# Where the modulation dots of a macaron transformer layer stand: four per up round and the rest in the down stage

## The chip, the cores and the metric

The kernel runs on the eight cores of one Trainium2 chip. Each core computes the first half of the layer for all 512 tokens and its own 64 tokens of the second half. The metric is the device time of the slowest core in microseconds (us), the median of several executions.

## The reference

A decoder layer for x of 512 tokens by 1024 features, with a conditioning vector c:

```python
mod = silu(c) @ w_ada + b_ada                  # 9 x 1024 values
sh1, sc1, gt1, sh2, sc2, gt2, sh3, sc3, gt3 = split(mod, 9)
n1 = modulate(rmsnorm(h, g_ffn1), sh1, sc1)
h  = h + 0.5 * gt1 * ((silu(n1 @ w1) * (n1 @ w3)) @ w2)        # D_FF = 2816
n  = modulate(rmsnorm(h, g_mix), sh2, sc2)
...                                                            # two gated token mixers, w_out
h  = h + gt2 * mixed
n3 = modulate(rmsnorm(h, g_ffn2), sh3, sc3)
h  = h + 0.5 * gt3 * ((silu(n3 @ w1') * (n3 @ w3')) @ w2')
```

w_ada is 1024 by 9216 in float32, 36 MB, and is read once, for one vector-matrix product.

## The kernel before, in words

All is float32. A weight product is made from three matmuls on rounded parts (float32r): high part times high, high times low, low times high (mm3, lines 1045 to 1048). So each weight unit needs a high part (w_hi, a copy on ScalarE, hi1, line 500) and a low part (w_lo, raw minus w_hi, on VectorE, lo1, line 748).

**Modulation.** The first 16 of the 72 blocks of 128 values of mod (shift and scale of the first block) are made at the start. The other 56 (ADA_TILES) are dots: one 128 x 1024 tile of w_ada (512 KB, ada_rest) times the broadcast silu(c), with an accumulated sum, one VectorE instruction each (dot, line 708). The tiles pass through a ring of two (ada_ring). GpSimd issues them (lines 414 to 417): tile t waits until t-1 dots are done (ada_sum), so that slot t % 2 is free. Nothing else stands on GpSimd's queue until the 56 are issued.

**Up stage.** Weight units 0 to 21, 1 MB each, two per round i of 11 (UP_PAIRS): an even one from w1, an odd one from w3. Units live in two buffers (raw, w_hi, w_lo), even and odd. Rounds 0 and 1 come out of the start. From round 2 on TensorE does 48 matmuls of the even unit, then 48 of the odd one (lines 1115 to 1124); before each it waits for that unit's low half (lo_done). ScalarE applies SiLU to the two w1 tiles, makes the high half of the next even unit behind the first of them, copies the two products as high parts of mid, and makes the high half of the next odd unit (lines 507 to 521). A high half of unit u waits until unit u-2 is used up (used, line 286). VectorE, in its order (lines 775 to 798), does per round: two dots; low half of the next even unit (2i+2); two dots; the two multiplications with the w3 tiles (line 789), which wait for TensorE; the two low parts of mid (line 792); low half of the next odd unit (2i+3); and the remaining two or three dots. The 56 dots are spread over rounds 2 to 10 as 6, 6, 6, 6, 7, 6, 6, 6, 7.

**Down stage.** Units 22 to 32 (w2), 1 MB each, in the same two buffers, 48 matmuls each (lines 1132 to 1143; the last two in halves of the tokens, lines 1161 to 1177). Low half 22 is made in round 10; low half 23 stands behind the last dots of round 10 (line 799); then the modulation sum (line 802) and four small coefficient instructions (lines 805 to 808), then low halves 24 to 32 (lines 809 to 810), then the residuals (line 816).

**Loads.** SyncE issues the weight loads in one order (lines 358 to 369): the load of unit u waits for the low half of unit u-2; from unit 25 on each is followed by one load of the second half's stream into its own ring, which waits until one more down unit is finished (down_units).

Of the kernel before, what the change touches and what calls it, by code (L numbers as in the profile page):

```python
# [27 lines left out]
KD = D // P  # L28
# [17 lines left out]
UP_PAIRS = KF // 2  # L46
UNITS1 = 3 * UP_PAIRS
# [30 lines left out]


ADA_TILES = 7 * KD  # L80
ADA_UPTO = [ADA_TILES * i // (UP_PAIRS - 2) for i in range(UP_PAIRS - 1)]
ADA_ROUNDS = [range(0)] * 2 + [range(ADA_UPTO[i], ADA_UPTO[i + 1]) for i in range(UP_PAIRS - 2)]

W2_ORDER = [4, 5, 6, 0, 1, 2, 3, 7]
Z_BANKS = (1, 2, 5, 6)
# [10 lines left out]
def layer_kernel(nc, columns, xT, ada_head, ada_rest, first_up, up1, down1, xw, gate_bias, stream, out):  # L96
    ctx = ExitStack()
    with ctx:
        place = [16640]

        def sb(name, shape, dt=F32, at=None):
            n = 1
            for v in shape[1:]:
                n *= v
            n *= 2 if dt == BF16 else 4
            off = place[0] if at is None else at
            if at is None:
                place[0] += -(-n // 32) * 32
            assert off + n <= 229344, (name, off + n)
            return nc.alloc_sbuf_tensor_at(name, shape, dt, offset=off)  # L110

        def sem(name):
            return ctx.enter_context(nc.semaphore(name))
# [10 lines left out]
        mod = sb("mod", [P, 9 * KD])  # L124
# [31 lines left out]
        ada_ring = sb("ada_ring", [P, 2, D])  # L156
# [84 lines left out]
        ada_in = [sem(f"ada_in{r}") for r in range(2)]  # L241
        ada_sum, mod_done, coef = sem("ada_sum"), sem("mod_done"), sem("coef")
# [49 lines left out]
        def splits_upto(u):  # L292

            return KD + u - 3
# [168 lines left out]
        def _(act):  # L463
# [140 lines left out]
            for n, (own, _) in enumerate(HALVES):  # L604
                a.activation(qi2[own, :, n * OWN:(n + 1) * OWN], ps[own, 3, 0:NT * OWN].rearrange("p (t q) -> p t q", q=OWN),
                             ACT.Copy).then_inc(qi_hi_done, 1)
# [8 lines left out]
            for n, (own, _) in enumerate(HALVES):  # L615
                a.activation(qsb[own, :, n * OWN:(n + 1) * OWN],
                             ps[own, 3, NT * OWN:2 * NT * OWN].rearrange("p (t q) -> p t q", q=OWN),
                             ACT.Copy, scale=HD ** -0.5).then_inc(qsb_done, 1)
# [15 lines left out]
            for n, (own, _) in enumerate(HALVES):  # L634
                a.activation(qd2[own, :, n * OWN:(n + 1) * OWN], ps[own, 3, 0:NT * OWN].rearrange("p (t q) -> p t q", q=OWN),
                             ACT.Copy, scale=cols[own, C_GQ:C_GQ + 1]).then_inc(qd_hi_done, 1)
# [68 lines left out]
        def _(dve):  # L705
            v = nc.vector

            def dot(w, sum_at, done):

                v.scalar_tensor_tensor(out=w, in0=w, scalar=1.0, in1=sc[:], op0=ALU.mult, op1=ALU.mult,  # L710
                                       accum_out=sum_at).then_inc(done, 1)
# [36 lines left out]
            def lo1(u):  # L748
                dve.wait_ge(hi_done, splits_upto(u))
                v.tensor_tensor(w_lo[u % 2][:], raw[u % 2][:], w_hi[u % 2][:].bitcast(F32), ALU.subtract).then_inc(lo_done, 1)  # L750
# [21 lines left out]
                first_n_lo(m)  # L772
            lo1(4)

            for i in range(UP_PAIRS):
                def ada(tiles):
                    for t in tiles:
                        dve.wait_ge(ada_in[t % 2], 16 * (t // 2 + 1))
                        at = 2 * KD + t
                        dot(ada_ring[:, t % 2, :], mod[:, at:at + 1], ada_sum)  # L780

                ada(ADA_ROUNDS[i][:2])
                if i >= 2:
                    lo1(2 * i + 2)
                ada(ADA_ROUNDS[i][2:4])
                for t in range(2):
                    dve.wait_ge(w3_tiles, 2 * i + t + 1)
                    dve.wait_ge(silu_done, 2 * i + t + 1)
                    v.tensor_tensor(nt[:, t, :], nt[:, t, :], ps[:, 4 * (i % 2) + 2 + t, :], ALU.mult).then_inc(mul_done, 1)  # L789
                for t in range(2):  # L790
                    dve.wait_ge(mid_hi_done, 2 * i + t + 1)
                    v.tensor_tensor(mid[:, 2 * i + t, 1, :], nt[:, t, :], mid[:, 2 * i + t, 0, :].bitcast(F32),
                                    ALU.subtract).then_inc(mid_lo_done, 1)
                if i == 0:
                    lo1(5)
                elif 2 <= i < UP_PAIRS - 1:
                    lo1(2 * i + 3)
                ada(ADA_ROUNDS[i][4:])
            lo1(2 * UP_PAIRS + 1)

            dve.wait_ge(ada_sum, ADA_TILES)
            v.tensor_tensor(mod[:, 2 * KD:], mod[:, 2 * KD:], cols[:, C_BADA + 2 * KD:C_BADA + 9 * KD], ALU.add).then_inc(mod_done, 1)
# [3 lines left out]
                                       in1=cols[:, C_G + 8 * q:C_G + 8 * q + 8], op0=ALU.add, op1=ALU.mult).then_inc(coef, 1)  # L806
            v.tensor_scalar(half_gate[:, 0, :], mod[:, 16:24], 0.5, None, ALU.mult).then_inc(coef, 1)
            v.tensor_scalar(half_gate[:, 1, :], mod[:, 64:72], 0.5, None, ALU.mult).then_inc(coef, 1)
            for u in range(2 * UP_PAIRS + 2, UNITS1):
                lo1(u)  # L810


            def residual(o, th):
                m, tok = W2_ORDER[o], half_tokens(th)
                dve.wait_ge(down_tiles, KD * th + o + 1)
                v.scalar_tensor_tensor(out=h[:, m, tok], in0=ps[:, m, tok], scalar=half_gate[:, 0, m:m + 1],
                                       in1=h[:, m, tok], op0=ALU.mult, op1=ALU.add).then_inc(h1, 1)
# [710 lines left out]
```

## Time and profile before

| | us |
|---|---|
| median of 3 runs | 629.11 |
| lowest and highest of them | 628.85 and 678.81 |
| the profiled execution, its own time | 629.97 |
| its span on the slowest core (core 5) | 628.4 |
| TensorE busy / VectorE busy, core 5 | 575.0 / 306.8 |

The span runs from a core's first to its last instruction; 1.57 us of the profiled execution lie outside it. The profile shows that one execution. PE is TensorE's matmul side, DVE VectorE, ACT ScalarE, POOL GpSimd, SP SyncE; the ending q marks an engine's sequencer or queue. Matmuls are pipelined: one that takes 0.39 us starts 0.2267 us after the one before.

### The profile page before, as it was taken

Reading aid. Unit: us, or ns where it says so; the run is one execution under the profiler, and the core shown is the slowest. Engines: PE = TensorE matmul, PEld = TensorE weight load, DVE = VectorE, ACT = ScalarE, POOL = GpSimd, SP = SyncE. Lnnn points to the kernel's source line nnn. Section 1 sums busy time; section 2 is a strip of 40 time slices with the busy share of each in tenths; the row PEclk is TensorE's granted clock in tenths of the full one; section 3 lists DMA queues with packets and bytes.
Section 4 is the critical chain, followed back from the end, with each engine's and each line's share of the span. In section 5 each row is a group of like instructions: output and inputs, shape, how many; then the busy total and the mean of one; then the engine's idle time right before and its main releaser. Section 6 shows DMA issues by size and latency. Waiting matters only on the chain.

```text
span 628.4 us, 8473 instructions; the slowest of 8 cores (618.7 to 628.4 us)
## 1 busy us (share of the span) xinstructions
PE 575.0 (91%) x3123; PEld 456.0 (73%) x3123; DVE 306.8 (49%) x480; ACT 172.3 (27%) x233; POOL 78.3 (12%) x105
## 2 busy tenths in 40 slices
PE   2699999999899699997799999989999999689985
PEld 2688888878687588885688888979778976466621
DVE  3499764656656458556321221587268851311101
ACT  4433533113123032233021212454442432210000
POOL 2000010111111111111000000639620000000000
PEclk9999999999899899999799999989999999989999
DMA  8994566757657576756466563110773599999995
GB/s 231 334 336 173 135 199 184 204 181 241 234 169 252 193 253 210 275 185 234 187 195 207 170 213 96 57 69 5 250 283 123 192 305 339 342 339 343 335 327 220
DMA packets 24376, 138.52 MB, mean 220 GB/s; under 512 B 2832, under 2 KB 3088, under 8 KB 12048
## 3 DMA queue, kind: packets, MB, share of 16 engines
q1 hardware_dynamic: 16272, 108.62, 51.9%
q0 software_dynamic: 8064, 29.36, 14.2%
q8 instruction: 25, 0.41, 0.3%
q14 instruction: 15, 0.12, 0.1%
HBM read 137.71 MB, written 0.26 MB: 220 GB/s over the span
## 4 chain that ended last, share of the span: by engine, by line
PE 48%; DMA 29%; DVE 9%; issue 8%; SPq 3%; ACT 2%; DVEq 0%; POOLq 0%; ACTq 0%
DMA ada_ring<-ada_rest 22%; PE ps L1232 9%; PE ps L1046 7%; PE ps L1048 7%; PE ps L1047 7%; DMA ring<-stream 5%; DVE ada_ring L710 5%; SPq L339 3%; PE ps L1102 2%; PE ps L1103 2%; PE ps L1107 2%; PE ps L1187 2%; PE ps L1188 2%; PE ps L1189 2%; DMA h<-xT 2%
## 5 line engine op out<-in xcount | busy, mean ns | idle before, releaser
L1046 PE MATMUL ps<-n_hi,w_hi 128*128 128x512 f32 x312 | 123.4, 395 | 9.1 <-DVE w_lo L750 9.1
L1047 PE MATMUL ps<-n_lo,w_hi 128*128 128x512 f32 x312 | 122.8, 394 | 0.0
L1048 PE MATMUL ps<-n_hi,w_lo 128*128 128x512 f32 x296 | 116.2, 392 | 0.0
L750 DVE TENSOR_TENSOR w_lo<-raw,w_hi 128x2048 fp32r<-128x2048 f32 x29 | 66.4, 2290 | 88.6 <-ACT w_hi L503 88.6
L710 DVE SCALAR_TENSOR_TENSOR ada_ring<-ada_ring,sc 128x1024 f32<-128x1024 f32 x56 | 67.7, 1223 | 72.1 <-DMA ada_ring<-ada_rest 71.6
L1046 PE MATMUL ps<-mid,w_hi 128*128 128x512 f32 (+1 forms) x208 | 75.2, 362 | 7.1 <-DVE w_lo L750 7.1
L503 ACT ACTIVATE w_hi<-raw 128x2048 fp32r<-128x2048 f32 x29 | 55.4, 1912 | 84.5 <-PE ps L1048 84.2
L1046 PEld LDWEIGHTS ps<-n_hi,w_hi 128*128 128x128 f32 x312 | 59.2, 190 | 23.8 <-issue 11.4
L1047 PE MATMUL ps<-mid,w_hi 128*128 128x512 f32 (+1 forms) x208 | 74.8, 359 | 0.0
L1048 PE MATMUL ps<-mid,w_lo 128*128 128x512 f32 (+1 forms) x208 | 74.6, 359 | 0.0
L1047 PEld LDWEIGHTS ps<-n_lo,w_hi 128*128 128x128 f32 x312 | 59.4, 191 | 12.1
L1048 PEld LDWEIGHTS ps<-n_hi,w_lo 128*128 128x128 f32 x296 | 56.4, 191 | 11.9
L417 POOL DMA_DIRECT2D ada_ring<-ada_rest x56 | 29.8, 532 | 259.5 <-DVE ada_ring L710 197.7
L1046 PEld LDWEIGHTS ps<-mid,w_hi 128*128 128x128 f32 x208 | 39.7, 191 | 13.6 <-issue 7.9
L517 ACT ACTIVATE mid<-nt 128x512 fp32r<-128x512 f32 x22 | 13.6, 633 | 128.8 <-DVE nt L789 128.8
L1232 PE MATMUL ps<-ring,own_n 128*64 128x256 f32 x352 | 41.7, 391 | 2.8 <-DVE own_n L1024 2.8
L1048 PEld LDWEIGHTS ps<-mid,w_lo 128*128 128x128 f32 x208 | 39.7, 191 | 5.8
L1047 PEld LDWEIGHTS ps<-mid,w_hi 128*128 128x128 f32 x208 | 39.7, 191 | 5.8
L1232 PEld LDWEIGHTS ps<-ring,own_n 128*64 128x64 f32 x352 | 25.4, 140 | 14.9 <-issue 3.9
L1188 PE MATMUL ps<-ring_lo,n_hi 128*128 128x256 f32 (+1 forms) x96 | 28.0, 292 | 0.0
L1232 PE MATMUL ps<-ring,mid_own 128*64 128x512 f32 x88 | 20.9, 601 | 6.3 <-DMA ring<-stream 6.3
L1232 PE MATMUL ps<-ring,n_own 128*64 128x256 f32 x224 | 26.1, 382 | 0.0
(246 smaller groups left out, 733.3 us busy)
## 6 DMA issues: line engine op xcount, KB each, us to landing
ring<-stream SPq DMA_DIRECT2D x59, 1024.0 KB, 17.5
ada_ring<-ada_rest POOLq DMA_DIRECT2D x56, 512.0 KB, 5.3
raw<-up SPq DMA_DIRECT2D x18, 1024.0 KB, 6.5
raw<-down SPq DMA_DIRECT2D x11, 1024.0 KB, 5.3
slab<-ada_head SPq DMA_DIRECT2D x8, 1024.0 KB, 22.4
first_raw<-first_up SPq DMA_DIRECT2D x8, 512.0 KB, 19.8
h<-xT SPq DMA_DIRECT2D x4, 512.0 KB, 11.1
ring<-xw SPq DMA_DIRECT2D x1, 800.0 KB, 8.2
```

What stands on the lines that cost most here:

```text
L339: sp_q.dma_start(ring[slot][:], stream[v - 1]).then_inc(ring_in[slot], 16)
L417: pool.dma_start(ada_ring[:, t % 2, :], ada_rest[t]).then_inc(ada_in[t % 2], 16)
L503: a.activation(w_hi[u % 2][:], raw[u % 2][:], ACT.Copy).then_inc(hi_done, 1)
L517: a.activation(mid[:, 2 * i + t, 0, :], nt[:, t, :], ACT.Copy).then_inc(mid_hi_done, 1)
L710: v.scalar_tensor_tensor(out=w, in0=w, scalar=1.0, in1=sc[:], op0=ALU.mult, op1=ALU.mult, accum_out=sum_at).then_inc(done, 1)
L750: v.tensor_tensor(w_lo[u % 2][:], raw[u % 2][:], w_hi[u % 2][:].bitcast(F32), ALU.subtract).then_inc(lo_done, 1)
L1046: pe.matmul(dst, whi, xhi, start=first, stop=False, skip_group_check=True)
L1047: pe.matmul(dst, whi, xlo, start=False, stop=False, skip_group_check=True)
L1048: return pe.matmul(dst, wlo, xhi, start=False, stop=last, skip_group_check=True)
L1102: pe.matmul(dst, whi, n_hi[:, k, :], start=k == 0, stop=False, skip_group_check=True)
L1188: pe.matmul(dst, n_hi[:, k, tok], w[1], start=False, stop=False, skip_group_check=True)
L1232: ins = pe.matmul(dst[c * OWN:(c + 1) * OWN], x, w[c], start=first, stop=last, skip_group_check=True)
```

## The change

VectorE's order is changed, nothing else. Each round from 2 to 10 has four dots: two ahead of the even low half, one behind it, and one between the two multiplications; none behind the odd low half. The 20 dots left stand in the down stage in groups of 3, 3, 3, 3, 3, 3 and 2: the first group ahead of low half 23, each further one behind low half 22+j. The modulation sum and the coefficients move behind low half 32.

```diff
-ADA_UPTO = [ADA_TILES * i // (UP_PAIRS - 2) for i in range(UP_PAIRS - 1)]
-ADA_ROUNDS = [range(0)] * 2 + [range(ADA_UPTO[i], ADA_UPTO[i + 1]) for i in range(UP_PAIRS - 2)]
+ADA_UP = 4
+ADA_ROUNDS = [range(0)] * 2 + [range(ADA_UP * i, ADA_UP * (i + 1)) for i in range(UP_PAIRS - 2)]
+ADA_LEFT = range(ADA_UP * (UP_PAIRS - 2), ADA_TILES)
+ADA_DOWN = [ADA_LEFT[3 * j:3 * j + 3] for j in range(UP_PAIRS)]
...
                 ada(ADA_ROUNDS[i][:2])
                 if i >= 2:
                     lo1(2 * i + 2)
-                ada(ADA_ROUNDS[i][2:4])
+                ada(ADA_ROUNDS[i][2:3])
                 for t in range(2):
                     dve.wait_ge(w3_tiles, 2 * i + t + 1)
                     dve.wait_ge(silu_done, 2 * i + t + 1)
                     v.tensor_tensor(nt[:, t, :], nt[:, t, :], ps[:, 4 * (i % 2) + 2 + t, :], ALU.mult).then_inc(mul_done, 1)
+                    if t == 0:
+                        ada(ADA_ROUNDS[i][3:])
...
-                ada(ADA_ROUNDS[i][4:])
-            lo1(2 * UP_PAIRS + 1)
+            for j in range(UP_PAIRS):
+                if j:
+                    lo1(2 * UP_PAIRS + j)
+                ada(ADA_DOWN[j])
...
-            for u in range(2 * UP_PAIRS + 2, UNITS1):
-                lo1(u)
```

## Rows read from the trace of the kernel before

**Rows 1.** Spans and mean granted TensorE clock of two cores

```profile
core 3: 624.8 us, clock 0.964
core 5: 628.4 us, clock 0.978
```

**Rows 2.** Core 5's chain by engine; TensorE's waits (total, times, longest), 66 to 400 us

```profile
PE 48%; DMA 29%; DVE 9%; issue 8%; SPq 3%; ACT 2%; DVEq 0%; POOLq 0%; ACTq 0%
...
PE ps L1046 <- DVE w_lo L750: 16.2, 6, 5.8
```

**Rows 3.** Windows, core 5: width, busy PE, PEld, DVE, ACT, POOL, clock, DMA share, GB/s

```profile
74.00:269.00 195.00, 185.87 (x801) 151.88 (x801) 114.82 (x146) 52.42 (x53) 24.81 (x47) 0.98 0.67 217
269.00:293.00 24.00, 22.67 (x100) 18.50 (x99) 14.52 (x19) 6.03 (x6) 3.17 (x6) 1.00 0.62 220
293.00:317.00 24.00, 18.21 (x74) 14.65 (x73) 8.54 (x14) 3.83 (x2) 0.53 (x1) 0.86 0.44 161
303.00:391.00 88.00, 88.00 (x387) 72.84 (x385) 17.54 (x8) 13.51 (x8) 0.00 (x0) 0.99 0.57 189
502.00:589.00 87.00, 79.51 (x667) 53.21 (x665) 23.56 (x54) 18.64 (x38) 0.00 (x0) 0.96 0.99 335
```

**Rows 4.** Timeline of TensorE, core 5: matmuls behind an idle stretch (in brackets)

```profile
165.33 0.72 PE L1046 MATMUL ps<-n_hi,w_hi 128*128 128x512 f32 x1 [2.27 <-DVE w_lo L750]
...
216.50 0.69 PE L1046 MATMUL ps<-n_hi,w_hi 128*128 128x512 f32 x1 [5.08 <-DVE w_lo L750]
...
284.99 0.47 PE L1046 MATMUL ps<-mid,w_hi 128*128 128x512 f32 x1 [1.33 <-DVE w_lo L750]
...
301.93 0.76 PE L1046 MATMUL ps<-mid,w_hi 128*128 128x512 f32 x1 [5.79 <-DVE w_lo L750]
```

**Rows 5.** Timeline of ScalarE, core 5: SiLU (L512) and hi copies (L503)

```profile
84.33 0.60 ACT L512 ACTIVATE nt<-ps 128x512 f32<-128x512 f32 x1 [4.02 <-PE ps L1048]
...
272.25 0.60 ACT L512 ACTIVATE nt<-ps 128x512 f32<-128x512 f32 x1 [3.27 <-PE ps L1048]
...
296.23 1.91 ACT L503 ACTIVATE w_hi<-raw 128x2048 fp32r<-128x2048 f32 x1 [3.68 <-PE ps L1048]
314.75 1.92 ACT L503 ACTIVATE w_hi<-raw 128x2048 fp32r<-128x2048 f32 x1 [16.61 <-PE ps L1048]
325.62 1.92 ACT L503 ACTIVATE w_hi<-raw 128x2048 fp32r<-128x2048 f32 x1 [8.96 <-PE ps L1048]
```

**Rows 6.** Timeline of ScalarE, core 3: SiLU of round 2 and last hi copy

```profile
86.61 0.60 ACT L512 ACTIVATE nt<-ps 128x512 f32<-128x512 f32 x1 [4.02 <-PE ps L1048]
...
387.56 1.91 ACT L503 ACTIVATE w_hi<-raw 128x2048 fp32r<-128x2048 f32 x1 [8.96 <-PE ps L1048]
```

**Rows 7.** Timeline of VectorE, core 5: end of round 2, last dot, first residual

```profile
95.92 0.69 DVE L789 TENSOR_TENSOR nt<-nt,ps 128x512 f32<-128x512 f32 x1 [3.76 <-PE ps L1048]
...
97.43 0.69 DVE L792 TENSOR_TENSOR mid<-nt,mid 128x512 fp32r<-128x512 f32 x1 [0.23 <-ACT mid L517]
...
298.23 1.22 DVE L710 SCALAR_TENSOR_TENSOR ada_ring<-ada_ring,sc 128x1024 f32<-128x1024 f32 x1 [2.78 <-DMA ada_ring<-ada_rest]
...
299.38 2.29 DVE L750 TENSOR_TENSOR w_lo<-raw,w_hi 128x2048 fp32r<-128x2048 f32 x1
...
397.40 0.48 DVE L816 SCALAR_TENSOR_TENSOR h<-ps,half_gate,h 128x256 f32<-128x256 f32 x1 [2.19 <-PE ps L1048]
```

**Rows 8.** Modulation tiles: all 56 landings, two issued at 273 us, last issue

```profile
DMA to landing us min/median/max: 3.7/5.3/8.5
...
ada_ring<-ada_rest POOLq DMA_DIRECT2D x2, 512.0 KB, 6.9
...
294.48 0.53 POOL L417 DMA_DIRECT2D ada_ring<-ada_rest  x1 [4.57 <-DVE ada_ring L710]
```

**Rows 9.** DMA queues over the span: packets, MB, share of 16 engines

```profile
q1 hardware_dynamic: 16272, 108.62, 51.9%
q0 software_dynamic: 8064, 29.36, 14.2%
```

More of the change, by code:

```diff
@@ L773, in _, with ada @@
             lo1(4)
-            for i in range(UP_PAIRS):
[L776 to L780, printed above, removed]
+            def ada(tiles):
+                for t in tiles:
+                    dve.wait_ge(ada_in[t % 2], 16 * (t // 2 + 1))
+                    at = 2 * KD + t
+                    dot(ada_ring[:, t % 2, :], mod[:, at:at + 1], ada_sum)
+            for i in range(UP_PAIRS):
                 ada(ADA_ROUNDS[i][:2])
```

## The prediction

> **What bounds the kernel now.** I read the cores' spans first: core 5 ends last at 628.4 us, core 3 at 624.8 us [rows 1]. Then the waits of TensorE: in the up and down stages it has one releaser only, the low half of a weight unit (w_lo, line 750), 16.2 us in six waits; the chain of waits gives PE 48% of the span and DMA 29%, the latter mostly tiles of the modulation matrix in the ring of two [rows 2]. TensorE never waits for a weight transfer there. Then the windows: in the rounds the DMA share is 0.67 at 217 GB/s, in the steady down stage 0.57 at 189 GB/s, and from 502 to 589 us, where the second half of the layer streams its weights, 0.99 at 335 GB/s [rows 3]. So the DMA engines have room in the up stage, less than one might think in the down stage, and none at the end.
>
> The timeline of TensorE shows where the 16.2 us lie: at boundaries between weight units, 2.27 and 5.08 us in the up stage, 1.33 us at the first down unit, 5.79 us at the second [rows 4]; two small ones make up the rest. An idle stretch costs more than itself. The starts of the SiLU activations are 21.76 us apart when nothing is late (96 matmuls of 0.2267 us, start to start), and a down unit takes 10.88 us (48 of them): hi copies at 314.75 and 325.62 us [rows 5]. From the SiLU of round 2 (84.33) to that of round 10 (272.25) are 187.92 us, eight rounds want 174.08: 13.84 us lost. From there to the hi copy at 296.23 are 23.98 us where 99 matmuls want 22.2: 1.8 lost. From 296.23 to 314.75 are 18.52 where 10.88 do: 7.64 lost [rows 5]. Sum **23.3 us on core 5** for 16.2 us of idle. The surplus is restart (about 0.4 each) and clock: in the stretch with the 5.79 us hole the granted clock is 0.86, part of it at the 1.2 GHz level, while the stretch around the 1.33 us hole stays at 1.00, all at 2.4 GHz [rows 3, 4].
>
> Why is w_lo late? VectorE is not short of time, it waits in order for ring tiles. Between the odd low half of a round and the even one stand four dots (two of this round, two of the next). Two find their tiles landed, two need tiles issued only after the first two freed the slots, 6.9 us to land beside a weight load [rows 8]. Before the second down unit it is the dot at 298.23, whose tile was issued at 294.48; the low half follows at 299.38 [rows 7, 8], TensorE restarts at 301.93 [rows 4].
>
> **The up rounds after the change.** Between odd and even low half stand two dots. Let T be a round's start. The SiLU comes at T+10.5, the hi copy of the next even unit behind it takes 1.9 us until about T+13.1, the even low half 2.2 us until T+15.4 (VectorE's 2.29 us rows start 2.2 us apart from what follows them); the third dot ends near T+16.6, the first multiplication follows, the fourth dot ends near T+18.4. Tiles for the next round's first two dots are thus issued by T+17.2 and T+19.0. They are wanted when the odd low half is done, 5.9 us into the next round: last multiplication at 95.92, 0.34 after the round's end, last mid low half ending 98.13 [rows 7], then copy and split until about T+27.7. That leaves 10.5 and 8.7 us for a landing whose worst row is 8.5 and median 5.3 [rows 8]. The two tiles for the third and fourth dot have 7.7 and 8.4 us, and if late they delay a multiplication that has the rest of the round. So all up-stage holes and the one of the first down unit go: 13.84 + 1.8 = **-15.6 us**. The fourth dot now sits between the multiplications; 1.15 us lies in a 5.4 us hole (tile 0 of w3 is ready three quarters through the round), cover enough. Uncovered it would shift the odd low half, which has 5 us before its half-round.
>
> **The second down unit.** Let R be the end of the last round. Here the change leaves three dots ahead of low half 23. VectorE finishes the mid halves at R+2.55 [rows 7]; dots 36 and 37 end at R+3.7 and R+4.85; tile 38 is issued at R+4.3 (dot end to issue 0.6) and lands after 3.7 (alone) to 5.3 (median) [rows 8]; I take 4.5, as no weight load is under way then. Dot 38 runs R+8.9 to 10.05, the low half to R+12.3, TensorE starts at R+12.55 instead of R+10.88. Loss 1.7, with restart **1.8 us** in place of 7.64 (bounds 0.9 and 3.5, the latter with 1.7 of clock). So -5.8.
>
> **Down units 2 to 6, the new cost.** Each now needs three dots and a low half per 10.88 us. A ring slot turns over in dot 1.15 + end to issue 0.6 + landing L + wake 0.09; two slots, three dots: cycle = 1.5 x (1.84 + L). Even at L = 5.4. The trace of before has no dots in this stage, so L is bounded: 3.7 (alone) and 8.5 (worst of 56) [rows 8]. What a tile meets here: the stream load and the down load, 2 x 1.05 MB per unit, are 189 GB/s [rows 3]; three tiles of 0.52 MB add 145, together some 335 GB/s, just what the saturated stretch moves at share 0.99 [rows 3]. So tiles nearly always have company, but not two loads starting with them. I take L = 6.0, between the median 5.3 and the 6.9 of a pair issued with a load. Cycle 11.76, late by 0.9, with restart 1.0 per unit. Five units (the seventh group has two dots and fits): **+5.0 us**; bounds 0 (L up to 5.4) and, at L = 8.5, a cycle of 15.5, late by 4.6, with 0.3 restart and 1.7 of clock 6.6 each, +33.
>
> The Trainium skill (DMA: Bandwidth & Descriptors, "Queues, rings and completion order") says that a DMA engine serves its queues in turn, a packet each. Here packets differ: queue 1 moved 108.62 MB in 16272, 6.7 KB each, queue 0 29.36 MB in 8064, 3.6 KB [rows 9]. By turns of packets the tiles would get 35% of some 340 GB/s when both are busy, 119 GB/s: 4.4 us of transfer in place of 1.5, L = 3.7 + 2.9 = 6.6, cycle 12.7, 2.1 lost per unit and 10.5 in place of 5.0. The 6.9 of the contested pair lies near that, the median 5.3 does not; it is rival C.
>
> **Covered at nothing.** The same 56 tile issues stand on GpSimd's queue with nothing behind them until the mixer. The modulation sum and the four coefficient instructions (0.7 us) move behind low half 32; VectorE then idles 2.19 us before the first residual [rows 7], and without that cover they would cost their 0.7. SyncE's loads hang on low halves and on finished down units: a low half done later issues the load two units ahead later, with over 8 us in hand. The stream loads take part in the contention but are first wanted after the stage.
>
> **Sum.** Core 5: 628.4 - 23.3 + 1.8 + 5.0 = 611.9. It is not the last then. Core 3: from its SiLU of round 2 (86.61) to its last hi copy (387.56) 300.95 us [rows 6], where 8 x 21.76 + 22.2 + 8 x 10.88 = 283.3 do: it loses 17.7 and would be at 607.1 with no hole; 607.1 + 6.8 = 613.9. The profiled execution took 629.97, 1.57 over its span, and 0.86 over the median 629.11. So 613.9 + 1.57 - 0.86 = 614.6, said as **615 us**.
>
> **Rivals.**
> A, the forecast: 615. Chance 0.48.
> B, no loss after the second down unit, L at most 5.4: 607.1 + 1.8 + 0.7 = 610. For it: median 5.3, and ring loads may yield. Against: share 0.57 before the tiles are added [rows 3]. 0.2.
> C, tiles share by packet, L = 6.6 to 6.9: 10.5 to 14 us in the five units, 620 to 623. For it: packet sizes and the 6.9 [rows 8, 9]. 0.2.
> D, saturation with the clock, the one that ends slower: from L = 6.9 on each unit is late by 2.3 us or more, which in the up stage was enough for the lower clock (2.27 cost 4.3 in all), so 4.3 per unit, and the gain is nearly used up: 607.1 + 0.7 + 5 x 4.3 + 3.5 = 632.8. At L = 8.5 it is 607.1 + 0.7 + 33 + 3.5 = 644. For it: demand equals the saturated rate. Against: the worst landing is a rarity, and a late unit lowers the demand. 0.07.
> E, the holes go but the end does not follow, since the last stretch is a stream at share 0.99: 628 or so. For it: that share [rows 3]. Against: the stream loads wait for slots that the chain of TensorE frees, and the 391 to 502 us stretch before was light. 0.05.
>
> **Numbers.** Range 608.5 to 624: B's low end with some play, C inside, D and E outside. A measurement of this kernel tells about 2% (12.6 us) from no change, that is below 616.5. B and two thirds of A are below: faster 0.54; rest of A, C, E and part of D within: 0.42; slower 0.04.
>
> **What would show it.** No idle of TensorE before w_lo in the up rounds; a hole of about 1.5 us at the second down unit; holes of 0.5 to 1.2 us at units 2 to 6 with landings near 6.0 there, none later; the DMA share above 0.9 in those units; granted clock 1.00 throughout them. Landings above 6.6, or a clock below 1 in the down stage, would prove me wrong towards C or D; no holes there towards B; an end that keeps its time, E.

## The result and the profile after

The kernel after takes 631.66 us (median of nine executions, lowest 628.93), the kernel before, on the same chip, 628.70 (nine, lowest 625.92). The ratio is 1.0062, 95% interval 1.0031 to 1.0092: no gain, and if anything 4 us lost. One execution of each kernel took far longer (700.19 us, with a granted clock of 0.80 to 0.82 on the cores of one die, and 678.81), and the ratio leaves such executions out. The forecast of 615 us (608.5 to 624) was wrong; the time is that of rival D (632.8), which had a chance of 0.07. The profiled execution after took 631.26 us.

Spans and mean granted TensorE clock of two cores after:

```profile
core 5: 619.3 us, clock 0.969
core 7: 629.7 us, clock 0.953
```

The slowest core is another one: core 5 [rows 1] has come down from 628.4 to 619.3, core 7 ends last. So core 7 is the one to read. Its page has the chain of waits, shares of the span by engine:

```profile
PE 71%; DMA 18%; DVE 5%; issue 3%; ACT 2%; SPq 1%; DVEq 0%; ACTq 0%; POOLq 0%
...
L1048 PE MATMUL ps<-n_hi,w_hi 128*128 128x512 f32 x312 | 121.5, 389 | 0.0
...
L1048 PE MATMUL ps<-mid,w_hi 128*128 128x512 f32 (+1 forms) x208 | 78.3, 376 | 14.5 <-DVE w_lo L752 14.5
```

The last figure of a group is the idle time ahead of it. The up stage (n_hi) has none left; the down stage (mid) has 14.5 us, where core 5 had 16.2 in both together before [rows 2]. TensorE's waits for low halves are six on every core, 12.1 us in all on core 2 to 19.5 on core 4, and none of them before 270 us. Before, cores 0 to 7 waited 10.6 to 16.2 us in the up and down stages together. Where core 7's lie, in TensorE's timeline:

```profile
283.64 0.47 PE L1048 MATMUL ps<-mid,w_hi 128*128 128x512 f32 x1 [1.12 <-DVE w_lo L752]
298.35 0.77 PE L1048 MATMUL ps<-mid,w_hi 128*128 128x512 f32 x1 [3.54 <-DVE w_lo L752]
313.70 0.47 PE L1048 MATMUL ps<-mid,w_hi 128*128 128x512 f32 x1 [2.78 <-DVE w_lo L752]
329.37 0.77 PE L1048 MATMUL ps<-mid,w_hi 128*128 128x512 f32 x1 [2.91 <-DVE w_lo L752]
344.74 0.47 PE L1048 MATMUL ps<-mid,w_hi 128*128 128x512 f32 x1 [1.32 <-DVE w_lo L752]
358.76 0.47 PE L1048 MATMUL ps<-mid,w_hi 128*128 128x512 f32 x1 [2.86 <-DVE w_lo L752]
```

The rounds are whole, the first down unit too. The second down unit (283.64) waits 1.12 us (0.41 to 2.28 on the eight cores), where 5.79 stood [rows 4]. Then every unit up to the seventh waits. What it costs is read from ScalarE's timeline (SiLU of round 2, then the hi copies, each released when a down unit ends):

```profile
86.16 0.60 ACT L514 ACTIVATE nt<-ps 128x512 f32<-128x512 f32 x1 [4.02 <-PE ps L1050]
...
282.62 1.91 ACT L505 ACTIVATE w_hi<-raw 128x2048 fp32r<-128x2048 f32 x1 [7.58 <-PE ps L1050]
294.91 1.91 ACT L505 ACTIVATE w_hi<-raw 128x2048 fp32r<-128x2048 f32 x1 [10.37 <-PE ps L1050]
311.02 1.91 ACT L505 ACTIVATE w_hi<-raw 128x2048 fp32r<-128x2048 f32 x1 [14.20 <-PE ps L1050]
...
371.62 1.92 ACT L505 ACTIVATE w_hi<-raw 128x2048 fp32r<-128x2048 f32 x1 [13.71 <-PE ps L1050]
```

From 86.16 to 282.62 are 196.46 us, and eight rounds of 21.76 and 99 matmuls of 0.2267 want 196.5: nothing is lost, where core 5 lost 15.4 before (the forecast has 22.2 us for the 99 matmuls, which take 22.4, and so 15.6). The second down unit takes 12.29 instead of 10.88: 1.4 lost (forecast 1.8). The next five take 371.62 - 294.91 = 76.71 where 54.4 would do: **22.3 us lost, 4.5 per unit** (forecast 5.0 in all; D said 4.3 per unit). Of these 13.4 are idle, 8.9 are restart and clock. From 371.62 on each unit takes 10.88 again.

Windows, core 7 (the columns of [rows 3]):

```profile
74.00:269.00 195.00, 195.00 (x862) 161.49 (x862) 108.35 (x129) 56.92 (x58) 18.70 (x36) 1.00 0.57 192
...
285.00:362.00 77.00, 63.60 (x245) 50.38 (x244) 29.83 (x36) 9.55 (x5) 7.92 (x15) 0.89 0.70 248
...
328.00:343.00 15.00, 13.63 (x47) 11.04 (x48) 5.45 (x8) 0.47 (x1) 1.23 (x3) 0.77 0.65 246
343.00:357.00 14.00, 11.58 (x50) 8.93 (x48) 5.79 (x8) 2.92 (x2) 1.56 (x4) 1.00 0.69 262
```

In the late units (285 to 362) the granted clock is 0.89 in the mean, with part of it at 1.2 GHz: 0.77 around the hole of 2.91 us, 1.00 (all 2.4 GHz) around that of 1.32. And the DMA engines are busy to 0.70, at 248 GB/s, not to the 335 that I had added up. So the stage is not saturated as a whole. What makes the tiles late has to be looked for inside a unit.

VectorE's timeline shows one turn of it, core 7:

```profile
310.01 1.23 DVE L712 SCALAR_TENSOR_TENSOR ada_ring<-ada_ring,sc 128x1024 f32<-128x1024 f32 x1 [7.27 <-DMA ada_ring<-ada_rest]
...
311.16 2.29 DVE L752 TENSOR_TENSOR w_lo<-raw,w_hi 128x2048 fp32r<-128x2048 f32 x1
313.36 1.22 DVE L712 SCALAR_TENSOR_TENSOR ada_ring<-ada_ring,sc 128x1024 f32<-128x1024 f32 x1
...
316.91 1.23 DVE L712 SCALAR_TENSOR_TENSOR ada_ring<-ada_ring,sc 128x1024 f32<-128x1024 f32 x1 [2.32 <-DMA ada_ring<-ada_rest]
...
325.68 1.23 DVE L712 SCALAR_TENSOR_TENSOR ada_ring<-ada_ring,sc 128x1024 f32<-128x1024 f32 x1 [7.53 <-DMA ada_ring<-ada_rest]
```

The tiles issued beside it, in GpSimd's timeline:

```profile
311.80 0.53 POOL L419 DMA_DIRECT2D ada_ring<-ada_rest  x1 [7.98 <-DVE ada_ring L712]
315.15 0.53 POOL L419 DMA_DIRECT2D ada_ring<-ada_rest  x1 [2.82 <-DVE ada_ring L712]
318.70 0.53 POOL L419 DMA_DIRECT2D ada_ring<-ada_rest  x1 [3.03 <-DVE ada_ring L712]
```

and the loads, in SyncE's:

```profile
313.52 0.33 SPq L365 DMA_DIRECT2D raw<-down  x1
313.94 0.38 SPq L341 DMA_DIRECT2D ring<-stream  x1
```

The low half ends at 313.45. It releases TensorE (313.70) and the next weight load (313.52), and behind that load in SyncE's order stands the stream load, whose own wait (the unit finished at 311) is over by then: 313.94. The dot behind the low half frees a slot, and its tile is issued at 315.15. So three transfers, 2.6 MB, start within 1.6 us. The tile issued at 311.80, 1.7 us ahead of the two loads, is used at 316.91, 5.1 us later; the one issued at 315.15 is used at 325.68, 10.5 us later. That one is the loop: dot 1.15, low half 2.20, dot 1.15, to the issue 0.64, then 10.5 make the 15.67 us from 310.01 to 325.68. It is even with a unit of 10.88 at a landing of 5.7. The transfers then all end together, and the engines stand still until the next late low half starts three more. The view of transfers for core 7, 290 to 345 us (the first two lines are busy share in tenths and GB/s in 40 slices; below, the median to landing):

```profile
DMA  8996002999799950019989999700079999993000
GB/s 278 383 419 250 6 0 63 402 316 298 212 357 402 414 223 0 0 24 360 325 238 268 304 411 405 322 12 0 0 223 372 352 375 384 423 399 140 12 0 0
...
ada_ring<-ada_rest POOLq DMA_DIRECT2D x10, 512.0 KB, 7.7
```

Full for some 11 us, empty for 3 to 4, and again: the transfers are bunched by the very wait that they cause. Inside a bunch the engines are full: in the one from 313 to 326 us two loads and three tiles, 3.7 MB, pass at 238 to 411 GB/s. So the long landing fits transfers that share full engines inside the bunch, although the mean share of the stage is 0.70. Over core 7's 56 tiles the landings are 4.1 to 10.4 us with a median of 6.2, where core 5's were 3.7, 5.3 and 8.5 before [rows 8].

### The profile page after: what moved, and what is told of

Its sections match the earlier page's. It is cut to its first block, busy times and chain, and to the rows that moved or that the text cites. A ratio compares the mean times of both kernels' runs of the same rounds, so it can differ in the third digit from the quotient of the medians.

```text
span 629.7 us, 8473 instructions; the slowest of 8 cores (616.7 to 629.7 us)
## 1 busy us (share of the span) xinstructions
PE 579.7 (92%) x3123; PEld 459.7 (73%) x3123; DVE 309.4 (49%) x480; ACT 172.3 (27%) x233; POOL 78.3 (12%) x105
## 4 chain that ended last, share of the span: by engine, by line
PE 71%; DMA 18%; DVE 5%; issue 3%; ACT 2%; SPq 1%; DVEq 0%; ACTq 0%; POOLq 0%
PE ps L1048 14%; PE ps L1050 14%; PE ps L1049 14%; PE ps L1234 11%; DMA ada_ring<-ada_rest 11%; DMA ring<-stream 5%; PE ps L1104 2%; PE ps L1105 2%; PE ps L1109 2%; PE ps L1189 2%; PE ps L1191 2%; PE ps L1190 2%; DVE ada_ring L712 2%; DMA h<-xT 2%; PE ps L1065 1%
## 5 line engine op out<-in xcount | busy, mean ns | idle before, releaser
L1048 PE MATMUL ps<-n_hi,w_hi 128*128 128x512 f32 x312 | 121.5, 389 | 0.0
L1049 PE MATMUL ps<-n_lo,w_hi 128*128 128x512 f32 x312 | 121.4, 389 | 0.0
L1048 PE MATMUL ps<-mid,w_hi 128*128 128x512 f32 (+1 forms) x208 | 78.3, 376 | 14.5 <-DVE w_lo L752 14.5
L1049 PE MATMUL ps<-mid,w_hi 128*128 128x512 f32 (+1 forms) x208 | 77.0, 370 | 0.0
L1050 PE MATMUL ps<-mid,w_lo 128*128 128x512 f32 (+1 forms) x208 | 76.8, 369 | 0.0
L1050 PEld LDWEIGHTS ps<-n_hi,w_lo 128*128 128x128 f32 x296 | 55.6, 188 | 11.5
L1048 PEld LDWEIGHTS ps<-mid,w_hi 128*128 128x128 f32 x208 | 41.0, 197 | 23.0 <-issue 16.9
L1050 PEld LDWEIGHTS ps<-mid,w_lo 128*128 128x128 f32 x208 | 41.1, 198 | 6.5
L1234 PE MATMUL ps<-ring,own_n 128*64 128x256 f32 x352 | 43.3, 402 | 2.8 <-DVE own_n L1026 2.8
L1049 PEld LDWEIGHTS ps<-mid,w_hi 128*128 128x128 f32 x208 | 41.3, 199 | 6.3
L1234 PEld LDWEIGHTS ps<-ring,own_n 128*64 128x64 f32 x352 | 26.3, 144 | 15.7 <-issue 5.2
L791 DVE TENSOR_TENSOR nt<-nt,ps 128x512 f32<-128x512 f32 x22 | 15.0, 687 | 33.8 <-PE ps L1050 32.5
L514 ACT ACTIVATE nt<-ps 128x512 f32<-128x512 f32 x22 | 12.8, 588 | 61.4 <-PE ps L1050 61.3
## 6 DMA issues: line engine op xcount, KB each, us to landing
h<-xT SPq DMA_DIRECT2D x4, 512.0 KB, 11.7
ring<-xw SPq DMA_DIRECT2D x1, 800.0 KB, 10.5
```

What stands on the lines that cost most here:

```text
L514: a.activation(nt[:, t, :], ps[:, 4 * (i % 2) + t, :], ACT.Silu).then_inc(silu_done, 1)
L1048: pe.matmul(dst, whi, xhi, start=first, stop=False, skip_group_check=True)
L1049: pe.matmul(dst, whi, xlo, start=False, stop=False, skip_group_check=True)
L1050: return pe.matmul(dst, wlo, xhi, start=False, stop=last, skip_group_check=True)
L1234: ins = pe.matmul(dst[c * OWN:(c + 1) * OWN], x, w[c], start=first, stop=last, skip_group_check=True)
```

## The experiments

Theory: two slots and three dots per unit, with a landing lengthened by the bunch, make the low halves late; each late unit also pays in clock. Rivals: VectorE's own work or order; the bytes (a saturated stage); the turns of packets between the queues; an end that doesn't follow. The first four kernels shared a chip with the kernel before (630.61 us, 628.44 to 632.14). The kernel after was not run again on this chip or on the two that follow; where a time is set against its 631.66, that was measured elsewhere, beside 628.70 for the kernel before.

**floor.** Leaves out the last 20 dots and their tiles; the 20 blocks of mod that they make are zero. What the up stage's gain is worth by itself.

```diff
-ADA_DOWN = [ADA_LEFT[3 * j:3 * j + 3] for j in range(UP_PAIRS)]
+ADA_DOWN = [range(0)] * UP_PAIRS
+ADA_DONE = ADA_UP * (UP_PAIRS - 2)
...
+            v.memset(mod[:, 2 * KD + ADA_DONE:], 0.0).then_inc(slope_done, 1)
```

> Leaves out the last 20 dots and their 20 tiles (those values of mod are zero), all else as in the changed kernel. Every theory: no idle of TensorE ahead of w_lo in up rounds or down units. If the end follows the stage one for one, the slowest core falls to 601 to 608 us of span and the time to 603 to 610. If the end were held by the stream of the second half, the time would stay near 625 to 630. This is the time that no placing of the 20 dots can beat by much.

Measured 613.80 us, ratio 0.9684 (0.9641 to 0.9727); the profiled execution 608.95, spans 599.8 to 607.4. The window of its core 7 that answers to 285:362 above:

```profile
285.00:362.00 77.00, 77.00 (x341) 63.75 (x340) 16.89 (x8) 13.42 (x7) 0.00 (x0) 1.00 0.55 193
```

No idle, clock 1.00, 341 matmuls where the kernel after does 245. Without any hole the time is 16.8 us below the kernel before, and the end follows the stages: E falls. What a kernel without holes gains is lost again by the 20 dots. The time itself is 3.8 us above the 603 to 610 expected; two_each and ring4 below also have the waits that were expected and times above the range, by 3.2 and 1.7 us (see the end of the next section).

**two_each.** Two dots per down unit over ten units, not three over seven. Same bytes, same ring; only the rate is lower.

```diff
-ADA_DOWN = [ADA_LEFT[3 * j:3 * j + 3] for j in range(UP_PAIRS)]
+ADA_DOWN = [ADA_LEFT[2 * j:2 * j + 2] for j in range(UP_PAIRS)]
```

> Two dots behind each of ten down low halves instead of three behind six. Theory 1 (ring of two slots: with three dots the third always waits for a tile that was issued together with the down load and the stream load that the late low half itself released): with two dots per unit both tiles have a whole unit to land, so no holes at the down units, total loss below 1 us per core, time 606 to 611. Theory 2 (the DMA engines are full: 335 GB/s wanted): now 289 GB/s are wanted for ten units, so holes shrink but stay where company is there, 0.3 to 1 us per unit, time 612 to 618.

Measured **614.21 us**, ratio 0.9734 (0.9716 to 0.9752): faster than the kernel before, and as good as leaving the dots out. Windows of core 7, and as the last line one of core 5:

```profile
285.00:362.00 77.00, 77.00 (x342) 63.77 (x341) 33.60 (x37) 13.42 (x7) 7.39 (x14) 1.00 0.94 301
...
502.00:589.00 87.00, 77.34 (x619) 46.73 (x616) 16.79 (x42) 12.46 (x25) 0.00 (x0) 0.96 0.99 340
...
502.00:589.00 87.00, 80.24 (x574) 48.74 (x573) 16.79 (x42) 11.29 (x24) 0.00 (x0) 0.79 1.00 337
```

Core 7's tiles, in the view of transfers from 269 to 362 us:

```profile
ada_ring<-ada_rest POOLq DMA_DIRECT2D x18, 512.0 KB, 7.8
```

DMA share 0.94 at 301 GB/s, landings of 7.8 us in the median, as long as in the late units of the kernel after (7.7), and not one wait for a low half on any core. So neither a busy stage nor a landing of that length makes a hole by itself. The longest landings are shorter than in the kernel after: 8.4 to 9.4 us over the eight cores, against 9.5 to 11.5. With two dots a slot turns once per unit, 1.84 + L, which is even at a landing of 9.0. SyncE's loads also stay apart, since the low half is done well before the boundary at which the stream load goes (SyncE's timeline):

```profile
314.12 0.33 SPq L341 DMA_DIRECT2D ring<-stream  x1
318.52 0.33 SPq L365 DMA_DIRECT2D raw<-down  x1
```

4.4 us between them, where they were 0.42 apart after.

**ring4.** Three dots per unit as in the kernel after, but from tile 38 on four slots (in the space of n_lo, free by then).

```diff
+ADA_DEEP = ADA_UP * (UP_PAIRS - 2) + 2
...
+        ada_deep = sb("ada_deep", [P, 4, D], at=n_lo_at)
...
+                if t == ADA_DEEP:
+                    pool.wait_ge(w3_tiles, KF)
...
+                elif t >= ADA_DEEP + 4:
+                    pool.wait_ge(ada_sum, t - 3)
```

> Three dots per unit as in the changed kernel, but from tile 38 on the tiles go to four slots in the space of n_lo, which is free once the last up matmul is done. Bytes per down unit are unchanged. Theory 1 (two slots): the tiles run ahead, low halves 24 to 28 are in time, holes below 0.5 us, time 608 to 613. Theory 2 (engines full): the tiles come no faster, holes of 1 to 3 us per unit stay, time 622 to 630.

Measured 614.69 us (613.94 to 617.76). Window of core 6:

```profile
269.00:303.00 34.00, 34.00 (x152) 28.16 (x151) 21.01 (x27) 6.96 (x5) 6.33 (x12) 1.00 0.96 304
```

The engines carry more than in the late units of the kernel after (share 0.96, 304 GB/s), TensorE never stops on core 6, and on the worst core it waits 0.7 us in all for low halves in this stage. That the bytes are too many falls; that the ring of two is too shallow for three dots per unit is shown.

**stream_late.** The kernel after with the stream loads beside the late units moved: none until unit 29, then two per unit. It takes one of the three transfers out of the bunch.

```diff
-                v = u - 2 * UP_PAIRS - 3
+                v = 2 * (u - 2 * UP_PAIRS - 7)
...
+                    load(v + 1)
```

> As the changed kernel, but the stream loads of the second half start at unit 29, two per unit, when the dots are done. A tile then has only the 1 MB down load beside it. Theory 1: landings fall from a mean near 6.9 us to 5 to 6, the cycle to about 11 to 12 us, holes to 0 to 1 us without the lower clock, time 611 to 618. Theory 2: 241 GB/s wanted, engines not full, holes gone too, time 608 to 612. If the price of the change were VectorE's work or order alone, holes would stay at 2 to 4 us and the time near 631.

Measured 622.27 us, ratio 0.9885 (0.9837 to 0.9933). TensorE's timeline, its slowest core 4:

```profile
295.29 0.47 PE L1049 MATMUL ps<-mid,w_hi 128*128 128x512 f32 x1 [1.85 <-DVE w_lo L753]
308.06 0.47 PE L1049 MATMUL ps<-mid,w_hi 128*128 128x512 f32 x1 [1.61 <-DVE w_lo L753]
319.71 0.47 PE L1049 MATMUL ps<-mid,w_hi 128*128 128x512 f32 x1 [0.49 <-DVE w_lo L753]
332.48 0.47 PE L1049 MATMUL ps<-mid,w_hi 128*128 128x512 f32 x1 [1.61 <-DVE w_lo L753]
348.25 0.76 PE L1049 MATMUL ps<-mid,w_hi 128*128 128x512 f32 x1 [4.62 <-DVE w_lo L753]
```

and its windows:

```profile
280.00:343.00 63.00, 55.79 (x241) 44.66 (x240) 27.66 (x33) 9.57 (x5) 7.91 (x15) 1.00 0.66 214
343.00:362.00 19.00, 14.38 (x53) 11.40 (x52) 8.11 (x8) 2.08 (x2) 0.53 (x1) 0.82 0.92 305
```

The expected 611 to 618 us was missed by 4.3. The median landing from 280 to 335 us is 5.6 us, the holes shrink to 0.5 to 1.9, and under them the clock stays at 1.00. The one unit that meets the doubled stream loads (348.25) waits 4.62 and falls to 0.82. My formula, 1.5 x (1.84 + L), gives at 5.6 a cycle of 11.2; measured are 37.19 us for the three turns from 295.29 to 332.48, 12.4 each. So a tile's company sets the landing, as the theory says, and the formula is too kind by 1.2 us. That this is because the three landings differ and the loop takes the longest is how I read it.

The next four shared another chip, whose granted clock was lower: the kernel before took 661.17 us there (641.59 to 682.27). Their times stand against that one only, and none has an interval; what follows rests on the traces and not on these times.

**dry_dots.** The 20 dots stay where they are and in the order they have, but read what lies in the ring; no tile is loaded for them, so their 20 blocks of mod are other values.

```diff
+ADA_LOADED = ADA_UP * (UP_PAIRS - 2)
...
-            for t in range(ADA_TILES):
+            for t in range(ADA_LOADED):
...
-                    dve.wait_ge(ada_in[t % 2], 16 * (t // 2 + 1))
+                    if t < ADA_LOADED:
+                        dve.wait_ge(ada_in[t % 2], 16 * (t // 2 + 1))
+                    else:
+                        dve.wait_ge(ada_sum, t)
```

> The last 20 dots stand where the changed kernel has them, but their tiles are not loaded: they multiply again what stands in the ring (20 values of mod are not the layer's). If VectorE's own 3 x 1.15 us per unit or the order of its queue made the holes, they stay at 2 to 4 us. If the landings made them, none is left at down units 2 to 6, nor at unit 1, and the spans are those of the kernel without the 20 dots, 600 to 613 us.

Measured 632.19 us. From its page, and the window of its core 3:

```profile
L1052 PE MATMUL ps<-mid,w_hi 128*128 128x512 f32 (+1 forms) x208 | 74.3, 357 | 0.0
...
285.00:362.00 77.00, 77.00 (x341) 63.76 (x340) 32.93 (x36) 13.43 (x7) 0.00 (x0) 1.00 0.55 192
```

No wait for a low half on any core, and in this window every core has the clock at 1.00, so the comparison with the kernel after holds there. Cores 2 and 3, whose clock was 1.00 in the rounds as well, end at 607.6 and 603.9 us, within the 599.8 to 607.4 of floor; the others had 0.81 in the first rounds and end at 627.7 to 630.3. VectorE's work and its order fall as the cause: it is the wait for the tiles.

**half_packets.** The Trainium skill (DMA: Bandwidth & Descriptors, "Queues, rings and completion order") has each DMA engine serve its queues in turn, a packet each; rival C rested on it. Here the down loads and the first stream loads go as two loads of 4 KB per partition each, so that their packets are no larger than the tiles' 4 KB. The cut shows the down loads.

```diff
...
-                    sp_q.dma_start(raw[u % 2][:].rearrange("p (k n) -> p k n", n=D),
-                                   down1[u - 2 * UP_PAIRS]).then_inc(raw_in[u % 2], 16)
+                    for k in range(2):
+                        sp_q.dma_start(raw[u % 2][:, k * D:(k + 1) * D],
+                                       down1[u - 2 * UP_PAIRS, :, k, :]).then_inc(raw_in[u % 2], 16)
```

> As the changed kernel, but every 1 MB down load and the stream loads 1 to 8 are two loads of 4 KB per partition instead of one of 8 KB, the size of the tiles' own rows. If a DMA engine serves queues by turns of packets, a tile beside them gets half instead of a third: the landing of about 10 us behind a down load and a stream load falls to 7 to 8.5, the loss over units 2 to 6 from 17 to 23 us to 8 to 15, time 620 to 626. If the share does not go by packet, landings stay near 10 and the time near 631, or a little above for the extra issues.

Measured 670.99 us. The packets of its core 6 from 290 to 350 us, in the view of transfers:

```profile
DMA packets 3577, 13.30 MB, mean 222 GB/s; under 512 B 408, under 2 KB 408, under 8 KB 3574
```

The landings of its 56 tiles, in the view of the ring's tiles:

```profile
DMA to landing us min/median/max: 3.7/6.6/12.1
```

Its waits for low halves (total, times, longest):

```profile
PE ps L1055 <- DVE w_lo L759: 17.0, 6, 5.1
```

All but 3 packets are now under 8 KB, and the landings are no shorter: the longest are 10.5 to 12.1 us over the eight cores, after 9.5 to 11.5. On its core 5, where the clock was 1.00 in the rounds (0.80 from 285 to 362 us), TensorE waits six times, up to 4.89 us; the tiles issued there right behind the loads, at 298.38 and 313.58 us, are used at 308.44 and 325.26, 10.1 and 11.7 us later, where 7 to 8.5 was expected if turns of packets set the landing. A tile's share by turns of packets would have risen from a third to a half; nothing of it is seen, and the measurement decides against it as the cause. The kernel after was not run on this chip, so the 10.5 us set against these come from another.

**low_first.** Each group of three dots one unit later, so that low half 23 stands ahead of the first: it takes the 1.1 us off the second unit and gives every low half a lead.

```diff
             for j in range(UP_PAIRS):
                 if j:
                     lo1(2 * UP_PAIRS + j)
-                ada(ADA_DOWN[j])
+                    ada(ADA_DOWN[j - 1])
```

> As the changed kernel, but low half 23 goes ahead of the first three dots, the groups each one unit later (behind 23, 24, ... 29). The ring theory: the hole at the second down unit goes (0.7 to 4.2 us), but the third low half still waits for three dots in every one of units 2 to 7, now six or seven of them late, so the loss of 17 to 23 us moves and does not shrink: 628 to 633. If the late start of low half 23 were what sets the burst going, the later units would be in time and the time 610 to 618.

Measured 661.30 us, as the kernel before there. TensorE's timeline of core 4, where the clock was 1.00 in the rounds:

```profile
315.40 0.57 PE L1048 MATMUL ps<-mid,w_hi 128*128 128x512 f32 x1 [2.33 <-DVE w_lo L752]
329.43 0.47 PE L1048 MATMUL ps<-mid,w_hi 128*128 128x512 f32 x1 [1.29 <-DVE w_lo L752]
343.67 0.77 PE L1048 MATMUL ps<-mid,w_hi 128*128 128x512 f32 x1 [3.09 <-DVE w_lo L752]
```

Neither what the theory nor what the rival said: the second to fourth down units have no hole on core 4, then holes come back. Core 5, the other one with 1.00 in the rounds, has five, from the fourth unit on. By ScalarE's hi copies the down units of these two lose 12.0 and 19.3 us, where those of the kernel after lose 17.6 to 26.3 over its eight cores. That the lead is used up first, since the rate is what it was, and the bunch then forms, is how I read it; what is shown is that a lead delays the loss and makes it smaller, and does not take it away.

**six_between.** The counts per round of the kernel before (6, 6, 6, 6, 7, ...), nothing in the down stage, with the order of the change: two ahead of the even low half, one behind it, the rest between the multiplications. Against the kernel before:

```diff
-                ada(ADA_ROUNDS[i][2:4])
+                ada(ADA_ROUNDS[i][2:3])
...
+                    if t == 0:
+                        ada(ADA_ROUNDS[i][3:])
...
-                ada(ADA_ROUNDS[i][4:])
```

> The kernel before with its six or seven dots per round, none in the down stage, but only two of them between the odd and the even low half: one behind the even low half and the other three or four between the two multiplications. Six dots through two slots take 3 x (1.84 + 5.3) = 21.4 us of the 21.76 of a round. If the place of the dots made the holes of before, the loss falls from 16 to 23 us to 2 to 8, time 614 to 620. If their number did, the low halves are late all the same, loss 15 us or more, time 626 to 634.

Measured 666.64 us. TensorE's timeline, core 5 (again 1.00 in the first rounds), and as the last line one of core 0:

```profile
131.60 0.47 PE L1047 MATMUL ps<-n_hi,w_hi 128*128 128x512 f32 x1 [2.47 <-DVE w_lo L750]
...
206.19 0.77 PE L1047 MATMUL ps<-n_hi,w_hi 128*128 128x512 f32 x1 [5.35 <-DVE w_lo L750]
...
310.54 0.76 PE L1047 MATMUL ps<-mid,w_hi 128*128 128x512 f32 x1 [4.02 <-DVE nt L789]
```

The two cores whose clock was 1.00 in the first rounds wait 9.4 and 9.5 us for low halves in the rounds, where the eight cores of the kernel before wait 4.0 to 9.1: with the order changed and the number kept, the holes of the rounds stay, so it took four dots in place of six to clear them. Four dots in the old order were not tried. The hole at the second down unit has gone on every core, as no dot stands behind the odd low half any more. But the order has a price of its own with this number: on six cores TensorE waits 3.0 to 4.7 us inside the first down unit for the last multiplication of the rounds (310.54), which stands behind four dots.

The last four ran on a third chip, whose granted clock was lower still: the kernel before took 663.67 us there (660.76 to 676.87). **low_first_b**, **six_between_b** and **half_packets_b** are the kernels above without the _b; **five_one** has five dots per round and one per down unit.

```diff
-ADA_UP = 4
+ADA_UP = 5
...
-ADA_DOWN = [ADA_LEFT[3 * j:3 * j + 3] for j in range(UP_PAIRS)]
+ADA_DOWN = [ADA_LEFT[j:j + 1] for j in range(UP_PAIRS)]
```

> The kernel of low_first again, on another chip, since the granted clock was lowered through most executions there. Its cores of full clock in the down stage lost 9 to 19 us there, none before the fifth down unit: low half 23 in time leaves each later low half the 6.5 us of lead that the kernel before had in this stage, and three dots per unit (late by about 2 us a unit) eat it up first. If that reading is right: no hole ahead of unit 25's successors, first holes at the fourth to sixth, loss 9 to 15 us per core, time 618 to 624. If it was the low clock that gave the time, losses are those of the changed kernel, 17 to 25, and the time 628 to 633.

> The kernel of six_between again, on another chip. At the lowered clock the rounds left the tiles more time and still holes of 1 to 5 us stood in the later rounds, and 5 to 8 us ahead of the first down unit. So number, not place: at full clock the loss is 15 us or more per core, time 626 to 636. If place is what counts, loss 2 to 8 us, time 614 to 620.

> The kernel of half_packets again, on another chip. There the tile behind a down load and a stream load landed after 9 to 12 us as with 8 KB packets. If packet size is no part of the cause: landings of 8.5 to 11 us at full clock, losses of 17 to 27 us, time 629 to 636. If the lowered clock hid it: landings 7 to 8.5, time 620 to 626.

> Five dots per round (two, low half, one, multiplication, two, multiplication) and one behind each of eleven down units. Ring theory: five dots through two slots want 2.5 x (1.84 + 5.3) = 17.9 us of the 21.76 of a round, one per down unit leaves ten us for its tile; no holes anywhere, loss below 1 us, time 609 to 615, as with two per down unit. If six failed for the place (tiles late ahead of the second multiplication) five may lose 1 to 4 us in the up rounds, time 614 to 618.

Measured 664.89, 665.70, 675.03 and 665.85 us. The expectations give their times for a clock of 1.00, so these times bear neither for them nor against them. A window of low_first_b, core 3:

```profile
285.00:362.00 77.00, 77.00 (x295) 64.10 (x294) 34.89 (x41) 13.72 (x10) 7.92 (x15) 0.81 0.80 244
```

At a granted clock of 0.81, 77 us take 295 matmuls instead of 341, so a unit takes some 12.5 us, the tiles have more time, and low_first_b and five_one have no hole on any core. Times are then no measure of the placing: the kernel before, six_between_b, with 1.4 to 4.9 us of waits for low halves on six cores, and these two without any lie within 2.2 us. half_packets_b is slower, with 11 to 15.5 us of waits on every core. It has the order of the kernel after, which was not run here, so whether its waits come from that order or from the split loads is open. For five_one at 2.4 GHz the question stays open too.

## Why the prediction was wrong

**The up rounds, right.** The forecast took 15.6 us out; on core 7 nothing is lost there any more, and no core waits for a low half in a round. floor shows the worth at the end, six_between that the new order does not do it with six dots.

**The second down unit, right in its mechanism.** 1.4 us lost on core 7, forecast 1.8 with bounds 0.9 and 3.5; over the eight cores it is 0.7 to 4.2, so core 3 lies above the upper bound and four cores just below the lower.

**Down units 2 to 6, the step that failed.** It was called 1.0 us per unit from L = 6.0, with the clock at 1.00; it is 4.5. The signs it named were a DMA share above 0.9 and a clock of 1.00 in those units; they are 0.70 and 0.89. The 22.3 us lie inside the bounds of 0 to 33 that the step gave itself, but the range of the forecast was cut narrower. Two things in it were wrong. I bounded the landing by rows where tiles met one load at a time, and wrote that tiles have company, "but not two loads starting with them". It is what happens in every turn on core 7 once a low half is late: the same end of a low half lets the weight load, the stream load behind it and the next tile go within 1.6 us, and the landing is 10.5 us in the turn shown. The lateness makes the company, and the company the lateness. And I took one mean landing for the three tiles, where the loop holds the worst of them together with the low half: 5.2 + 10.5, not 1.5 x (1.84 + L). With L = 6.0 the loop takes 5.14 + 6.0 = 11.1 and the formula 11.8, and with the median of 7.7 in the late units the formula gives 14.3 where 15.67 are measured. So the size of L is the larger part of the error, and one mean for three unlike landings the smaller.

**The clock.** I had its price in hand (2.27 us of idle cost 4.3 in all) and gave D 0.07 because the worst landing was "a rarity". The hole of 2.91 us brought 0.77, that of 4.62 in stream_late 0.82; those of 1.32 here and up to 1.9 us on core 4 there stayed at 1.00. The length of the hole does not settle it alone: in stream_late a hole of 2.24 us on core 3 left its unit at 1.00 (13.40 us for it), one of 2.23 us on core 7 brought 0.89 (14.94 us). The idle alone would have been 13.4 us over these five units; with clock and restart it is 22.3.

**D's own reason** was a saturated stage, from 335 GB/s of demand. That is not what happens: share 0.70, 248 GB/s after, and 0.94 without a hole in two_each; the engines are full only inside each bunch. D had nearly the right price by a wrong road, and its time agrees to about 1 us in part by luck: it has 3.5 us for the second down unit, where core 7 lost 1.4. **C** falls with half_packets and with the 22.3 us, **E** with floor, **B** with the kernel after itself.

**The end.** Without holes the time is some 614 us: floor 613.80 in the median (its profiled execution, 608.95, is its fastest), two_each 614.21, ring4 614.69. In two_each (cores 4 and 5) and ring4 (cores 6 and 7) one pair of cores has a granted clock of 0.79 from 502 to 589 us, with 574 matmuls recorded there on core 5 of two_each where its core 7 has 619, and these cores end last, at 611.7 to 612.5 us against 599 to 607 for the others. floor's profiled execution has 0.96 there on every core. Why it is one pair, and which one, was not tested; it stays open. So had the down units cost what was forecast, the last stretch could still have held the time above the sum made for core 3.

## What to carry to other kernels

When work that waits for transfers is moved into another stage, don't ask for the mean landing but for the loop: slot freed, issue, landing in the company that the late schedule itself makes, the work behind it in order, slot freed. Read from the issue queues which transfers hang on the same event; once that event is late they all start together. If the loop is close to even, lower the rate (two per unit: 614 us where the kernel before took 631, while three per unit gained nothing, at the same bytes) or deepen the ring; a lead delays and shrinks the loss without removing it, and the 13.4 us of idle that stood in the late units cost 22.3 with restart and clock.

## What was not expected of the hardware

- A 512 KB tile issued 1.7 us ahead of two 1 MB loads is used 5.1 us after its issue, one issued 1.6 us behind the first of them 10.5 us after, and making the loads' packets as small as its own does not shorten this (10.1 and 11.7 us in half_packets).
- The mean DMA share was 0.70 in the stage whose tiles came too late (the kernel after), and 0.94 in the one where none did (two_each).
- One pair of cores with a granted clock of 0.79 in the last stretch, in kernels in which TensorE has no hole before it.
- On a chip with a granted clock of 0.81 to 0.89 in the rounds and the down stage low_first_b and five_one have no hole at all, and four placings of the dots lie within 2.2 us (663.67 to 665.85).
